# The input of the first layer loaded by columns, beside its load by rows

### Which function is being tuned?

```python
for l in range(DEPTH):
    h = rmsnorm(x, norm_g[l])          # x * rsqrt(mean(x*x) + eps) * norm_g
    proj = h @ w_in[l]                 # (256, 1024) @ (1024, 4096): q, k, v, gates of two attentions
    ...                                # neighborhood attention, differential attention, gates
    x = x + y @ w_out[l]
```

### Which lines change?

x comes in twice. `x_cols` is x transposed on the host; it is loaded into `hn`, whose space is free then, in two halves of 512 KB, the first between the two halves of unit 0 and the second behind them. `h_hi` and `h_lo` are made from it where they were made from the transposes in PSUM, and the 16 transposes of TensorE go. x by rows, used for the sums of squares and as the residual, is loaded behind unit 2. The four warm-up matmuls stand together at the start. The squares' unused output goes to `pr1`, and ScalarE runs them behind unit 2's rounding.

```diff
-WARM_UP = (3, 1)
+WARM_UP = 4
...
+        x_T = hn.rearrange("p t d -> p (t d)").rearrange("p (k c) -> p k c", k=KC)
...
         def _(sp):
-            sp.dma_start(x[:, 0, :], x_in[0:P, :]).then_inc(x_in_sem[0], 16)
+
+            def x_columns(half):
+                rows = x_cols[512 * half:512 * half + 512, :].rearrange("(k p) n -> p k n", p=P)
+                sp.dma_start(x_T[:, 4 * half:4 * half + 4, :], rows).then_inc(x_cols_in[half], 16)
...
                 if u == 0:
-                    for k in range(0, 4, 2):
-                        sp.dma_start(into[:, k:k + 2, :], parts[0][:, k:k + 2, :]).then_inc(
-                            raw_in[0] if k else half_in, 16)
+                    sp.dma_start(into[:, 0:2, :], parts[0][:, 0:2, :]).then_inc(half_in, 16)
+                    x_columns(0)
+                    sp.dma_start(into[:, 2:4, :], parts[0][:, 2:4, :]).then_inc(raw_in[0], 16)
...
                 if u == 0:
-                    sp.dma_start(x[:, 1, :], x_in[P:2 * P, :]).then_inc(x_in_sem[1], 16)
+                    x_columns(1)
+                if u == 2:
+                    for t in range(NT):
+                        sp.dma_start(x[:, t, :], x_in[t * P:(t + 1) * P, :]).then_inc(x_in_sem[t], 16)
...
             def first_norm():          # ScalarE
+                squares_at = pr1.rearrange("p w t k -> p (w t k)").rearrange("p (t d) -> p t d", t=NT)
...
+                act.wait_ge(x_cols_in[1], 16)
+                for k in range(4, KC):
+                    ins = act.activation(h_hi[:, k, :], x_T[:, k, :], ACT.Copy, scale=scale[:, k:k + 1])
+                ins.then_inc(*S.inc("h_hi_second"))
                 for t in range(NT):
-                    act.wait_ge(*S.at("xT_done", "a0", t, 1))
-                    b = job_bank["xT_done", "a0", t, 1]
-                    for k in range(4):
-                        ins = act.activation(h_hi[:, 4 + k, t * P:(t + 1) * P], bank(b)[:, k * P:(k + 1) * P], ACT.Copy,
-                                             scale=scale[:, 4 + k:5 + k])
-                    ins.then_inc(*S.inc("h_hi_ready", "a0", t, 1))
-                fill(1)
+                    S.same("h_hi_ready", ("a0", t, 1), "h_hi_second", ())
+                fill(2)
                 act.wait_ge(*S.at("stat_filled"))
                 for t in range(NT):
                     act.wait_ge(x_in_sem[t], 16)
-                    act.activation(hn[:, t, :], x[:, t, :], ACT.Square, accum_out=st(t)).then_inc(
+                    act.activation(squares_at[:, t, :], x[:, t, :], ACT.Square, accum_out=st(t)).then_inc(
                         *S.inc("squares_ready", "a0", t))
-                    fill(2 + t)
                 fill(4)
...
             def first_norm():          # VectorE
+                dve.wait_ge(x_cols_in[0], 16)
                 for t in range(NT):
-                    dve.wait_ge(*S.at("xT_done", "a0", t, 0))
-                    tok, b = slice(t * P, (t + 1) * P), job_bank["xT_done", "a0", t, 0]
-                    dve.tensor_tensor(h_hi[:, 0:4, tok], bank(b).rearrange("p (k c) -> p k c", k=4),
+                    tok = slice(t * P, (t + 1) * P)
+                    dve.tensor_tensor(h_hi[:, 0:4, tok], x_T[:, 0:4, tok],
                                       scale[:, 0:4].unsqueeze(2).broadcast_to([P, 4, P]), ALU.mult).then_inc(
                         *S.inc("h_hi_first", t))
                     S.same("h_hi_ready", ("a0", t, 0), "h_hi_first", (t,))
-                    first_low(t, 0)
+                    first_low(0, t)
                     lows(0)
-                for t in range(NT):
-                    first_low(t, 1)
+                first_low(1, 0, 1)
                 lows(2)
...
             pe.wait_ge(*S.at("row_zeroed"))
-            warm_up(WARM_UP[0])
+            warm_up(WARM_UP)
             pe.wait_ge(first_in, N_FIRST)
             for layer in range(DEPTH):
                 name = f"a{layer}"
-                if layer == 0:
-                    norm_T(name, 0)
-                    warm_up(WARM_UP[1])
...
                 def between(s):
-                    if s == 0 and not layer:
-                        norm_T(name, 1)
+                    pass
```

More of the change, by code:

```diff
@@ L198, in column_fill, with program @@
     return {0: 2 * (s // 4) + 2, 1: 2 * (s // 4) + 3}.get(s % 4)
-def program(nc, known, x_in, w_in, w_out, ffn_in, ffn_out, pool_w, w_kv, w_q, w_o, ada_w, kv_ada_w,
+def program(nc, known, x_in, x_cols, w_in, w_out, ffn_in, ffn_out, pool_w, w_kv, w_q, w_o, ada_w, kv_ada_w,
             norm_cols, ada_b_cols, c_cols, na_bias, t5_bias, lam_rows, sub_cols, qk_rows,
@@ L346, in program @@
         stores = [name for steps in ROW_STORES.values() for name in steps.values()]
+        x_cols_in = [ctx.enter_context(nc.semaphore(f"x_cols_loaded{i}")) for i in range(2)]
         half_in = ctx.enter_context(nc.semaphore("first_half_loaded"))
@@ L1325, in first_norm, with first_low @@
                 scale, _ = norm_cols_of("a0")
[L1327 to L1331, removed]
+                def first_low(half, *tiles):
+                    tok = slice(tiles[0] * P, (tiles[-1] + 1) * P)
+                    for t in tiles:
+                        dve.wait_ge(*S.at("h_hi_ready", "a0", t, half))
+                    for kk in range(4 * half, 4 * half + 4):
                         ins = dve.scalar_tensor_tensor(
-                            out=h_lo[:, kk, tok], in0=bank(b)[:, k * P:(k + 1) * P], scalar=scale[:, kk:kk + 1],
+                            out=h_lo[:, kk, tok], in0=x_T[:, kk, tok], scalar=scale[:, kk:kk + 1],
                             in1=h_hi[:, kk, tok].bitcast(F32), op0=ALU.mult, op1=ALU.subtract)
-                    ins.then_inc(*S.inc("h_lo_ready", "a0", t, half))
+                    ins.then_inc(*S.inc("h_lo_first", half, tiles[0]))
+                    for t in tiles:
+                        S.same("h_lo_ready", ("a0", t, half), "h_lo_first", (half, tiles[0]))
+                dve.wait_ge(x_cols_in[0], 16)
                 for t in range(NT):
-                    dve.wait_ge(*S.at("xT_done", "a0", t, 0))
-                    tok, b = slice(t * P, (t + 1) * P), job_bank["xT_done", "a0", t, 0]
-                    dve.tensor_tensor(h_hi[:, 0:4, tok], bank(b).rearrange("p (k c) -> p k c", k=4),
+                    tok = slice(t * P, (t + 1) * P)
+                    dve.tensor_tensor(h_hi[:, 0:4, tok], x_T[:, 0:4, tok],
                                       scale[:, 0:4].unsqueeze(2).broadcast_to([P, 4, P]), ALU.mult).then_inc(
@@ L2421 @@
     arrays = {
-        "x_in": get("x").reshape(T, D)[order],
+        "x_in": get("x").reshape(T, D)[order], "x_cols": get("x").reshape(T, D)[order].T,
         "w_in": get("w_in"), "w_out": get("w_out"), "ffn_in": get("ffn_w_in_2"), "ffn_out": get("ffn_w_out_2"),
```

### What did one profiled run look like?

One profiled execution on the slowest core, in us unless ns is written; L12 is line 12 of the kernel. 1 busy time (PEld: TensorE's weight loads), 2 busy tenths in 40 slices (PEclk: granted clock), 3 DMA queues, 4 the chain that ended last, 5 costly groups with the idle time before them and its releaser, 6 DMA issues.

```text
span 1184.9 us, 15260 instructions
## 1 busy us (share of the span) xinstructions
PE 1161.9 (98%) x5688; PEld 952.7 (80%) x5688; DVE 823.6 (70%) x1152; ACT 583.4 (49%) x764; POOL 564.6 (48%) x418
## 2 busy tenths in 40 slices
PE   9999999999999999899999999999999999999998
PEld 6777787877788888888887888888888887888887
DVE  6896468856797797778769666797793666645423
ACT  5557564676543443644344267443342766443440
POOL 1365324575364552735535227665351563445360
PEclk9999999999999999999999999999999999999999
DMA  9976379846799997569898658799874534876650
GB/s 349 352 273 223 111 250 333 279 150 221 235 368 323 330 348 292 163 214 344 276 333 313 239 209 285 249 345 301 311 288 143 186 123 160 267 232 203 204 195 36
DMA packets 183833, 297.93 MB, mean 251 GB/s; under 512 B 8464, under 2 KB 102352, under 8 KB 183760
## 3 DMA queue, kind: packets, MB, share of 16 engines
q1 hardware_dynamic: 177696, 284.82, 69.7%
q10 hardware_dynamic: 6064, 12.14, 3.1%
HBM read 294.79 MB, written 2.13 MB: 251 GB/s over the span
## 4 chain that ended last, share of the span: by engine, by line
PE 84%; DVE 8%; ACT 4%; issue 2%; SPq 1%; DMA 1%; POOL 1%; ACTq 0%; DVEq 0%
PE ps L1893 26%; PE ps L1906 25%; PE ps L1898 25%; PE ps L2188 2%; PE ps L1990 1%; DVE w_lo L1222 1%; ACT w_hi L666 1%; DVE ps L1206 1%; DMA raw<-w_in 1%; PE ps L2047 1%; POOL stat L526 1%; PE ps L2106 1%; SPq L492 1%; PE ps L2036 1%; DVE ps L1318 1%
## 5 line engine op out<-in xcount | busy, mean ns | idle before, releaser
L535 POOL TENSOR_TENSOR w_lo<-raw,w_hi 128x512 fp32r<-128x512 f32 x348 | 485.4, 1427 | 428.3 <-ACT w_hi L666 428.1
L666 ACT ACTIVATE w_hi<-raw 128x2048 fp32r<-128x2048 f32 x188 | 354.5, 1909 | 102.3 <-PE ps L1906 68.2
L1893 PE MATMUL ps<-w_hi,h_hi 128*128 128x512 f32 x1120 | 313.0, 401 | 1.0 <-issue 0.8
L1906 PE MATMUL ps<-w_lo,h_hi 128*128 128x512 f32 x1120 | 301.4, 391 | 0.8 <-DVE w_lo L1222 0.4
L1898 PE MATMUL ps<-w_hi,h_lo 128*128 128x512 f32 x1120 | 300.5, 390 | 0.0
L1222 DVE TENSOR_TENSOR w_lo<-raw,w_hi 128x2048 fp32r<-128x2048 f32 x96 | 225.2, 2350 | 103.6 <-ACT w_hi L666 101.3
L1906 PEld LDWEIGHTS ps<-w_lo,h_hi 128*128 128x128 f32 x1120 | 209.3, 188 | 48.4 <-DVE w_lo L1222 2.7
L1898 PEld LDWEIGHTS ps<-w_hi,h_lo 128*128 128x128 f32 x1120 | 210.3, 188 | 45.9 <-DVE h_lo L1282 0.2
L1893 PEld LDWEIGHTS ps<-w_hi,h_hi 128*128 128x128 f32 x1120 | 202.3, 189 | 43.5 <-issue 5.5
L1206 DVE SCALAR_TENSOR_TENSOR ps<-ada_raw,ccol,ps 128x512 f32<-128x512 f32 x240 | 181.1, 754 | 7.9 <-DMA ada_raw<-ada_w 1.1
L950 ACT ACTIVATE a_hi<-ps 128x512 fp32r<-128x512 f32 x44 | 26.4, 599 | 156.4 <-PE ps L2188 156.4
(11 more groups left out here) (209 smaller groups left out, 964.1 us busy)
## 6 DMA issues: line engine op xcount, KB each, us to landing
raw<-ffn_in SPq DMA_DIRECT2D x176, 512.0 KB, 5.9
ada_raw<-ada_w SPq DMA_DIRECT2D x144, 512.0 KB, 7.3
raw<-ffn_out SPq DMA_DIRECT2D x44, 1024.0 KB, 6.6
raw<-w_in SPq DMA_DIRECT2D x31, 1024.0 KB, 8.4
raw<-w_out SPq DMA_DIRECT2D x8, 1024.0 KB, 5.0
ada_raw<-kv_ada_w SPq DMA_DIRECT2D x16, 512.0 KB, 7.9
raw<-w_kv SPq DMA_DIRECT2D x8, 1024.0 KB, 5.7
raw<-w_q SPq DMA_DIRECT2D x4, 1024.0 KB, 5.1
```

The costliest lines, as they stand in the source:

```text
L535: ins = pool.tensor_tensor(w_lo[:, u % RAW, piece], raw[:, u % RAW, piece], w_hi[:, u % RING, piece].bitcast(F32), ALU.subtract)
L666: act.activation(w_hi[:, u % RING, :], raw[:, u % RAW, :], ACT.Copy).then_inc(*S.inc("w_hi_ready", u))
L1893: pe.matmul(bank(b), hi[:, k_in_lhs + k, tok], wh[:, k, c * 512:(c + 1) * 512], start=start and k == 0, stop=False)
L1906: ins = pe.matmul(bank(b), hi[:, k_in_lhs + k, tok], wl[:, k, c * 512:(c + 1) * 512], start=False, stop=stop and k == nk - 1)
```

### How fast was the old version?

| | before |
|---|---|
| median of three runs | 1186.48 us |
| the profiled execution's own time | 1186.72 us |
| its span | 1184.9 us |
| TensorE busy | 1161.9 us, 98% |
| VectorE busy | 823.6 us, 70% |
| ScalarE busy | 583.4 us, 49% |
| GpSimd busy | 564.6 us, 48% |
| DMA, mean over the span | 251 GB/s |
| DMA, mean over the first 40 us | 359 GB/s |

### What was expected?

The prediction took TensorE to bound the kernel (98% busy), with the opening ordered by the fifth weight unit's load. It summed 1186.5 + 3.0 (2.7 bytes, 0.3 short runs) = 1189.5 us, 8 times in 10 between 1187.0 and 1191.5.

### What happened to the run time?

Change in run time: +0.36%.

The changed kernel takes 1190.82 us in the median of nine runs (1189.25 to 1193.90), the kernel before, run beside it, 1188.06 us (1186.45 to 1188.62). The ratio on record is 1.0036, 95% interval [1.0025, 1.0046]: slower, by 0.36% or about 4.3 us. It isn't the quotient of the two medians, which is 1.0023 or 2.8 us. The runs of either kernel lie in groups a few microseconds apart, so that a median can jump from one to the next; the means are 1191.52 and 1187.56 us, 4.0 us apart.

The account below looks back on a forecast made before the run.

Parts of the forecast that it names:

- the delay of the opening: At the first q's transposes: the chain behind the fifth weight unit moves whole, so they start at about 32.6, not 29.64 us.
- What bounds the opening: Opening: waits run from the fifth weight unit's late load (full DMA, 387 GB/s) to the first q's transposes at 29.64 us.
- The transposes bring nothing: Opening: about 0.9 us of TensorE's path goes with the 16 transposes, but is spent waiting for the next evacuation.
- 2.7 us for the bytes: Ahead of the fourth and fifth weight units: loading x twice adds 1.05 MB, 2.7 us at 387 GB/s.
- 0.3 us for the short runs: Opening loads: column copies have 1 KB runs where the rows had 4 KB; 0.3 us added, a guess.
- Nothing gives it back: After the opening: TensorE, idle for nearly 4 us there, has little idle time later, so the delay stays.
- the way to 1191.5 us: Behind the opening's wait: the long idle time lowers TensorE's clock for some microseconds, giving 1191.5 us; no separate chance given.

### Why was the prediction right in its mechanism and short in its size?

In short: the delay of the opening was forecast to a tenth of a microsecond (transposes at 32.6 us, measured 32.54), and what was missing in the sum is what the clock does behind the wait.

**What bounds the opening: right.** The prediction said that the first q's transposes hang on a chain from the landing of the fifth weight unit over ScalarE's rounding, VectorE's subtraction and the evacuation, and that the unit is late because the DMA is full. In the changed kernel the unit landed at 24.89 us and not 21.98, and the transposes started at 32.54 and not 29.64, with every link between as long as before.

**The transposes bring nothing: right.** It put TensorE's gain at 0.9 us, all of it to be spent waiting. The gain was 0.67 us at the seventh product. (It counted one warm-up matmul as added; there are four before and after, and one only moved to the start.) With x by rows loaded much later and all else of the change kept, the kernel took 1.0002 of the time before [0.9993, 1.0010], and TensorE waited 1.09 us for the evacuation.

**2.7 us for the bytes and 0.3 us for the short runs: right in sum, less so in parts.** Together they moved the transposes 2.90 us, so close to the forecast 3.0 partly by luck. The second load of x alone, put into the kernel before, moved them 2.21 us; the columns without bytes ahead of the unit, 0.34 us. These make 2.55; the last 0.35 us wasn't isolated. The 0.3 us for the short runs was a guess, and that 0.34 us was measured is no proof of its reason: that run also had the new order of loads and the new work of ScalarE and VectorE. For the short runs, the Trainium skill (DMA: Bandwidth & Descriptors, Why small descriptors are slow (HBM only)) names a fixed overhead of about three bus cycles for each packet beside one for each 32 bytes. By that, an estimate, 1 KB packets take 35 cycles per KB and 4 KB packets 32.8, which is 0.19 us on 1.05 MB at 387 GB/s. The 0.34 us measured is larger, and no run here varied the length of the runs alone.

**Nothing gives it back: right for the waits.** It said that TensorE has too little idle time later to take up the delay. At the first attention product, 59.92 us before and 64.20 after, the distance was 4.28 us, as at 40 us. It did shrink at about 100 us, but because the kernel before lost time there to its own clock, by 1.6 us.

**The step that failed: the sum left out the clock.** The prediction named a clock that falls behind nearly 4 us of idle time, but only as the way to 1191.5 us, and put nothing for it in the sum, which gave 3.0 us (0.25%) as the likeliest change. Measured was 0.36%, about 4.3 us. That the median, 1190.82 us, lies under the 1191.5 us named for a fall of the clock is in part luck: four of nine runs took 1193.44 us or more. In the profiled run TensorE waited 3.78 us, the granted clock in the 4 us from 32 us on was 0.57 (before: 1.00), a batch of transposes took 1.97 us where it had taken 1.09, and the distance grew from 2.90 to 4.29 us. With the wait filled by four matmuls whose results nobody reads, the transposes took 1.09 us and the ratio fell to 1.0019 [1.0010, 1.0028]. The Trainium skill (TensorE: Matmul & The Clock Gate, Part 1: The HAM clock gate) says that the slow clock is the default and activity lifts it; the trace agrees: 0.57 behind 3.78 us without a matmul, and 1.00 from 36 us on, with TensorE at work since 32.54.

**The main cause** of the measured outcome is the 1.05 MB of the second copy of x, put ahead of the fifth weight unit while the DMA is full until about 50 us: alone it moved the first q's transposes by 2.2 us and gave a ratio of 1.0018 [1.0008, 1.0027], and with those bytes loaded later there was no loss, 1.0002 [0.9993, 1.0010]. The fall of the clock behind the wait that it makes is the second part: 1.4 us in the profiled run, and 2.0 us by the step from 1.0036 to 1.0019 with the wait filled, whose intervals touch.

### What carries over to other kernels?

Where the DMA engines are full, a load's price is about its bytes over the rate (2.2 us measured here for 2.7), paid by everything queued behind it: look there for the first thing that an engine waits for, before counting the matmuls saved. If the end of a stretch is set by another chain, work taken off TensorE becomes idle time, and if that idle time grows to a few microseconds, add a term for the clock to the sum. When one consumer of a late load is untied, follow the other consumers too: with the first evacuation untied from the late unit, TensorE was 1.0 us ahead at 28.6 us and 1.5 us behind at 61.4, because VectorE's nearly full queue had begun late, partly through the reordering itself.

### What did the runs show of the hardware?

How the clock behaves behind a wait of about 3 us differs between runs. The kernel before has such a wait at another place, ahead of an attention product of the first layer. Its timeline of TensorE there:

```profile
97.61 1.53 PE L2106 MATMUL ps<-vb,pT 128*128 128x128 f32 x8 [2.86 <-ACT pT L738]
98.93 1.06 PE L2082 MATMUL ps<-ident,pr 128*128 128x128 f32 x4
99.64 2.06 PE L1893 MATMUL ps<-w_hi,h_hi 128*128 128x512 f32 x4
```

The same instructions in the changed kernel:

```profile
101.89 1.13 PE L2115 MATMUL ps<-vb,pT 128*128 128x128 f32 x8 [2.87 <-ACT pT L747]
102.86 0.60 PE L2091 MATMUL ps<-ident,pr 128*128 128x128 f32 x4
103.21 1.17 PE L1902 MATMUL ps<-w_hi,h_hi 128*128 128x512 f32 x4
```

Behind the same wait (at 97.61 and 101.89 us) one run fell to the low clock and the other didn't, and the distance between the kernels shrank there from 4.28 us to 2.68 us (instructions at 104.26 and 106.94) and grew back to 3.94 us by 600 us. That growth comes from one more fall, of the changed kernel. Ahead of 242.47 us it has waited 2.27 us for `pT`, its next group of four w_hi, h_hi matmuls takes 2.05 us, and the granted clock is 0.60 from 244 to 248. The kernel before waits 2.53 us at the same place, the group takes 1.17 us, and the clock stays at 1.00. So the 4.0 us between the two profiled spans are 2.9 us of delay and three falls of the clock: 1.4 us at 32 us and 1.3 us at 242 us in the changed kernel, less 1.6 us at 97 us in the kernel before. In the profiled run with the wait filled, the clock fell at none of the three places. Behind the 2.58 us of the kernel with the second load alone the clock stayed up. So two profiled spans of such a kernel can differ by a microsecond or two for no reason of the change. The nine runs of the changed kernel lie in two groups, 1189.25 to 1190.82 us at a mean granted clock of 0.996 to 0.997, and 1193.44 to 1193.90 us at 0.993; no run of the second group was traced, so where its falls lie isn't shown. Differences of this size need the times of many runs, or the start of the same instruction ahead of the first such wait.
